# Decode's walk B: forgets summed and bias made two steps ahead, keys copied by two engines in turn, log forgets gathered once by page

**Profiler page.** The page is one execution under the profiler, slowest core; times in us unless marked ns, Lnnn a source line. Parts: engine busy times, 40 slices in busy tenths (PEclk is TensorE's granted clock), DMA queues, the critical chain, the costliest instruction groups (busy, mean ns, idle before and its releaser), DMA issues. The chain is left out here.

```text
span 4349.0 us, 59835 instructions
## 1 busy us (share of the span) xinstructions
PE 3825.8 (88%) x22300; PEld 3147.0 (72%) x22300; DVE 2360.4 (54%) x4585; ACT 1852.1 (43%) x2767; POOL 1092.6 (25%) x1047
## 2 busy tenths in 40 slices
PE   6999558888898988988887659799999999999997
PEld 5788435556666655555365448699999999999997
DVE  4333158878888888883254436433343443533533
ACT  3333235667677777765421111232332332332421
POOL 0222264555445544300767310000000000000000
PEclk9999767899999999999888779899999999999998
DMA  4333221000000000000867324444445444444441
GB/s 148 115 115 115 90 89 35 24 30 18 23 18 18 18 13 18 13 1 14 284 194 216 113 102 130 137 116 125 128 127 139 114 123 135 122 123 132 124 133 56
DMA packets 452073, 412.45 MB, mean 95 GB/s; under 512 B 25840, under 2 KB 404411, under 8 KB 451852
## 3 DMA queue, kind: packets, MB, share of 16 engines
q1 hardware_dynamic: 403460, 256.99, 20.8%
q0 software_dynamic: 48400, 152.64, 10.7%
HBM read 339.73 MB, written 69.69 MB: 94 GB/s over the span
## 5 line engine op out<-in xcount | busy, mean ns | idle before, releaser
L1650 PE MATMUL ff_ps<-ff_h_high,ff_w_high 128*128 128x412 f32 x1760 | 619.6, 352 | 25.3 <-DVE ff_w_low L1744 25.3
L1651 PE MATMUL ff_ps<-ff_h_low,ff_w_high 128*128 128x412 f32 x1760 | 615.8, 350 | 0.0
L1652 PE MATMUL ff_ps<-ff_h_high,ff_w_low 128*128 128x412 f32 x1760 | 613.4, 349 | 0.0
L1744 DVE TENSOR_TENSOR ff_w_low<-ff_w_raw,ff_w_high 128x2048 fp32r<-128x2048 f32 (+1 forms) x150 | 375.7, 2504 | 188.7 <-ACT ff_w_high L1699 188.6
L1699 ACT ACTIVATE ff_w_high<-ff_w_raw 128x2048 fp32r<-128x2048 f32 (+1 forms) x150 | 311.4, 2076 | 360.1 <-PE ff_ps L1652 357.9
L507 DVE TENSOR_SCALAR_CACHE_REDUCE at_ties<-at_scores,at_cand 128x272 f32<-128x272 f32 (+14 forms) x306 | 431.7, 1411 | 9.8
L1640 POOL DMA_DIRECT2D out_Y<-ff_y x20 | 10.7, 534 | 1542.2 <-DVE ff_y L1795 1542.2
L1118 ACT ACTIVATE at_pT_sb<-tr 128x512 f32<-128x512 f32 x544 | 301.9, 593 | 192.5 <-PE tr L976 191.2
L956 PE MATMUL S<-at_kbT,at_queries_b 73*128 73x512 f32 (+16 forms) x768 | 303.5, 533 | 63.5 <-DMA at_kbT<-dram_KTD 37.6
L1650 PEld LDWEIGHTS ff_ps<-ff_h_high,ff_w_high 128*128 128x128 f32 x1760 | 331.3, 188 | 28.1 <-issue 26.0
L976 PE MATMUL tr<-ident,at_probs 128*128 128x128 f32 x2176 | 319.5, 288 | 30.4 <-ACT at_pT_sb L1118 29.3
(11 more groups left out here) (381 smaller groups left out, 7569.1 us busy)
## 6 DMA issues: line engine op xcount, KB each, us to landing
ff_w_raw<-in_w_gate SPq DMA_DIRECT2D x110, 512.0 KB, 4.0
ff_w_raw<-in_w_up SPq DMA_DIRECT2D x110, 512.0 KB, 5.3
ff_w_raw<-in_w_down SPq DMA_DIRECT2D x80, 704.0 KB, 6.4
out_PN<-pn POOLq DMA_DIRECT2D x17, 1000.0 KB, 6.0
at_q_raw<-dram_QTA SPq DMA_DIRECT2D x124, 128.0 KB, 2.9
x_in<-in_x_rows SPq DMA_DIRECT2D x17, 512.0 KB, 3.6
dram_HN<-x_in POOLq DMA_DIRECT2D x17, 512.0 KB, 7.5
dram_QTA<-qaiT POOLq DMA_DIRECT2D x17, 512.0 KB, 5.3
```

The lines of the kernel that those rows point to most:

```text
L1650: pe.matmul(out, w_high[p][:, w], high, start=first, stop=False)
L1651: pe.matmul(out, w_high[p][:, w], low, start=False, stop=False)
L1652: return pe.matmul(out, w_low[p][:, w], high, start=False, stop=last)
L1744: v.tensor_tensor(w_low[p][:, 0:cols], w_raw[p][:, 0:cols], w_high[p][:, 0:cols].bitcast(F32), ALU.subtract).then_inc(w_low_done, 1)
```

**Timings so far.**

| what | value |
|---|---|
| median of 3 runs | 4355.48 us |
| the profiled execution: its own time | 4350.69 us |
| the profiled execution: its span | 4349.0 us |
| busy in the span: TensorE, VectorE, ScalarE, GpSimd | 88%, 54%, 43%, 25% |
| 2060 to 2090 us (decode's start): DMA, TensorE busy | 279 GB/s, 10.0 of 30 us |
| 2090 to 2177 us (walk I): DMA, TensorE busy, granted clock | 273 GB/s, 78.5 of 87 us, 0.99 |
| 2177 to 2295 us (walk B, first part): the same | 194 GB/s, 99.7 of 118 us, 0.89 |
| 2295 to 2390 us (walk B, second part): the same | 216 GB/s, 71.5 of 95 us, 0.86 |
| 2390 to 2455 us (walk B, last part): the same | 196 GB/s, 47.6 of 65 us, 0.82 |

**Task.**

```python
def fox_sample(qb, b_kv, lf, cache_b_kv, cache_b_logf, page_table, l):
    kv_past = cache_b_kv[l, page_table].reshape(db, past, 2, B_KV_HEADS, HEAD_DIM)
    lf_past = cache_b_logf[l, page_table].reshape(db, past, B_HEADS)
    n = jnp.cumsum(lf, axis=1)
    rev = lax.cumsum(lf_past, axis=1, reverse=True)
    rp = jnp.concatenate([rev[:, 1:], jnp.zeros_like(rev[:, :1])], 1)
    bias_past = n_q + rp...            # log forgets of all later keys
    lg_past = einsum(q, kv_past[:, :, 0]) * scale + bias_past
    ...
    p = softmax(concatenate([lg_past, lg_new], -1))
    return einsum(p[..., :past], kv_past[:, :, 1]) + einsum(p[..., past:], b_kv[:, :, 1])
```

**Patch.** Log forgets are no longer gathered per step and run of 4 keys. At the decode's start four gathers fetch whole pages (4 KB rows, 2 MB in all) into the ring's fourth buffer, which walk I uses last; one transfer stores them in page order in a DRAM scratch, and one plain transfer per step, issued by SyncE, loads a step's log forgets from there. The sums of log forgets, the product that adds the later ones, and the bias are made two steps ahead, after the products of the step. VectorE takes the peak of a step before the next step's key copies. The turned keys go through the two PSUM buffers in the order sequence 0, 4, 1, 5, ..., so that ScalarE and VectorE copy in turn. The gathers of group A's chosen rows signal in two halves. Some semaphores are merged.

```diff
 # SyncE
+            sp.wait_ge(lf_rows, 16 * 4)
+            sp.dma_start(LFD.rearrange("(q p) n -> p q n", p=P), kv[:, 3, 0:4, :]).then_inc(moved, 16)
+            sp.wait_ge(moved, 32)
+            for s in range(4):
+                load_lf(s)
...
+            for s in range(4, STEPS):
+                sp.wait_ge(lf_step, 4 * (s - 3))
+                load_lf(s)
 # GpSimd
+            pool.wait_ge(moved, 16)
+            for q in range(4):
+                gather(kv[:, 3, q, :], CACHE_LF, page_col[:, q:q + 1], lf_rows)
             pool.wait_ge(runs_done, 2)
             for c in range(4):
+                if c == 3:
+                    pool.wait_ge(moved, 32)
...
                     gather(kv[:, at, b, :], CACHE_B, runs_b[:, b, 15 - s:16 - s], b_here[at])
-                    gather(lf[:, at, b, :], CACHE_LF, runs_b[:, b, 15 - s:16 - s], b_here[at])
 # TensorE
                 for j in range(4):
-                    keys = kv[:, at, 4 * u + j, :]
+                    for u in range(2):
+                        keys = kv[:, at, 4 * u + j, :]
...
-            front(0)
+            add_later(0)
+            lay_bias(0)
+            turn_k(0)
             products(0, 0)
             products(0, 1)
+            add_later(1)
             for n in range(STEPS):
                 sums = slots(n)
                 if n + 1 < STEPS:
-                    front(n + 1)
+                    lay_bias(n + 1)
                 for k in sums[0:1]:
                     add_up(k)
                 if n + 1 < STEPS:
+                    turn_k(n + 1)
                     products(n + 1, 0)
+                for k in sums[1:2]:
+                    add_up(k)
                 turn_p(n)
                 if n + 1 < STEPS:
                     products(n + 1, 1)
-                for k in sums[1:2]:
-                    add_up(k)
+                if n + 2 < STEPS:
+                    add_later(n + 2)
                 weigh(n)
 # VectorE
             for n in range(STEPS):
                 sums = slots(n)
-                if n + 1 < 16:
-                    sum_lf(n + 1)
-                    make_bias(n + 1)
+                peak(n)
                 for k in sums[0:1]:
                     counts(k)
-                peak(n)
+                    decide(k)
                 if n + 1 < STEPS:
                     copy_keys(n + 1)
-                for k in sums[0:1]:
-                    decide(k)
                 for k in sums[1:2]:
                     counts(k)
                     decide(k)
+                if n + 2 < STEPS:
+                    sum_lf(n + 2)
+                    make_bias(n + 2)
                 for k in sums[2:3]:
                     counts(k)
                 update(n)
```

More of the change, by code:

```diff
@@ L1814, with decode @@
 BH = NB * HEADS
-def decode(nc, PN, PAGES, PAGE_ROW, CACHE_A, CACHE_I, CACHE_B, CACHE_LF, CONST, PMOD, PICK, OWN_KEYS, EXPAND, OWN, SEQS, SC, MT, keep):
+def decode(nc, PN, PAGES, PAGE_ROW, PAGE_COL, LFD, CACHE_A, CACHE_I, CACHE_B, CACHE_LF, CONST, PMOD, PICK, OWN_KEYS, EXPAND, OWN, SEQS, SC, MT, keep):
     ident, ones = keep["ident"], keep["ones"]
@@ L1835, in decode @@
         runs = sb("runs", [P, NB * (16 + 4)], I32)
+        page_col = sb("page_col", [P, NB * (PAST // PAGE) // P], I32)
         runs_b = runs[:, 0:NB * 16].rearrange("p (b c) -> p b c", b=NB)
@@ L1930, in decode @@
         const_here = sem("const_here")
+        lf_rows = sem("lf_rows")
         runs_done = sem("runs_done")
@@ L1935, in decode @@
         new_copied = sem("new_copied")
-        v_new_ps = sem("v_new_ps")
-        dots_ps = sem("dots_ps")
-        relu_new_done = sem("relu_new_done")
+        new_ps_done = sem("new_ps_done")
         state_set = sem("state_set")
@@ L1941, in decode @@
         b_here = [sem(f"b_here{p}") for p in range(4)]
-        a_here = sem("a_here")
+        lf_here = sem("lf_here")
+        a_here = [sem(f"a_here{half}") for half in range(2)]
         pick = sem("pick")
@@ L1982, in unit_k @@
         def unit_k(n, u, j):
-            return 1 + 4 * GROUPS_I + (8 * n + (2 * (n - 1) if n else 0)) + 4 * u + j
+            return 1 + 4 * GROUPS_I + (8 * n + (2 * (n - 1) if n else 0)) + 2 * j + u
         def unit_p(n, u):
@@ L2031, in _ @@
         def _(sp):
+            sp.dma_start(page_col[:], PAGE_COL).then_inc(moved, 16)
             sp.dma_start(pages, PAGES).then_inc(const_here, 16)
@@ L2039, in _, with load_lf @@
             sp.dma_start(sooner[:], SEQS[1]).then_inc(const_here, 16)
+            def load_lf(s):
+                c = 15 - s
+                if s:
+                    sp.wait_ge(lf_here, 16 * s)
+                of = LFD.rearrange("(b c k) n -> c b (k n)", b=NB, c=16)[c].rearrange("b (p n) -> p b n", p=P)
+                sp.dma_start(lf[:, s % 4], of).then_inc(lf_here, 16)
+            sp.wait_ge(lf_rows, 16 * 4)
[3 more added lines that the diff above has]
+                load_lf(s)
             sp.wait_ge(i_scored, GROUPS_I + 1)
             sp.dma_start(SC, scores).then_inc(moved, 16)
-            sp.wait_ge(moved, 16)
+            sp.wait_ge(moved, 48)
             sp.dma_start(spread[:], SC.rearrange("b (c n) -> (b c) n", n=SPLIT_W)).then_inc(moved, 16)
-            sp.wait_ge(moved, 32)
+            for s in range(4, STEPS):
+                sp.wait_ge(lf_step, 4 * (s - 3))
+                load_lf(s)
+            sp.wait_ge(moved, 64)
             sp.wait_ge(pv_done, 14)
@@ L2054, in _ @@
             sp.wait_ge(stored, 16)
-            sp.wait_ge(moved, 80)
+            sp.wait_ge(moved, 112)
         @block.gpsimd
@@ L2084, in _ @@
             for r in range(DIGIT):
-                gather(kv_a[:, r, :], CACHE_A, rows_a[:, r:r + 1], a_here)
+                gather(kv_a[:, r, :], CACHE_A, rows_a[:, r:r + 1], a_here[r // 8])
         @block.tensor
@@ L2109, in _ @@
                 ins = pe.matmul(po[:, u * P:(u + 1) * P], expand[:, u, :], new[:, VB:VB + P], start=True, stop=True)
-            ins.then_inc(v_new_ps, 1)
+            ins.then_inc(new_ps_done, 1)
             pe.wait_ge(cleared, 2)
@@ L2118, in _ @@
                 ins = pe.matmul(new_ps[rows, 2 + b // 4:3 + b // 4], q_b[:, b, :], kn_b[:, b:b + 1], start=True, stop=True)
-            ins.then_inc(dots_ps, 1)
-            pe.wait_ge(relu_new_done, 1)
+            ins.then_inc(new_ps_done, 1)
+            pe.wait_ge(new_copied, 9)
             pe.wait_ge(state_set, 2)
@@ L2167, in add_up, with add_later @@
                 pe.matmul(total, (sooner if k == BITS + 1 else same)[:], count[:], start=True, stop=True).then_inc(total_ps, 1)
-            def open_b(n):
+            def add_later(n):
                 pe.wait_ge(lf_step, 4 * (n + 1))
@@ L2174, in open_b, with lay_bias @@
                 pe.matmul(later_ps, ones[:], lf_later[:], start=False, stop=True).then_inc(later_done, 1)
+            def lay_bias(n):
                 pe.wait_ge(bias_done, n + 1)
@@ L2184, in open_b, with turn_k @@
                 ins.then_inc(bias_used, 1)
-            def turn_k(n, u):
+            def turn_k(n):
                 at = n % 4
-                pe.wait_ge(b_here[at], 16 * 2 * NB * (n // 4 + 1))
+                pe.wait_ge(b_here[at], 16 * NB * (n // 4 + 1))
                 for j in range(4):
-                    keys = kv[:, at, 4 * u + j, :]
-                    turn(unit_k(n, u, j), 4, lambda r: keys[:, r * 256:r * 256 + P])
+                    for u in range(2):
+                        keys = kv[:, at, 4 * u + j, :]
+                        turn(unit_k(n, u, j), 4, lambda r: keys[:, r * 256:r * 256 + P])
             def products(n, u):
@@ L2244, in _ @@
             pe.wait_ge(exp_done, STEPS)
-            pe.wait_ge(moved, 80)
+            pe.wait_ge(moved, 112)
             for part in range(4):
@@ L2261, in _ @@
             ins.then_inc(pick_ps, 1)
-            pe.wait_ge(a_here, 16 * DIGIT)
             pe.wait_ge(pick, RANK)
             for r in range(DIGIT):
+                if r % 8 == 0:
+                    pe.wait_ge(a_here[r // 8], 16 * 8)
                 ins = pe.transpose(S[0:HD, r // 4, (r % 4) * P:(r % 4 + 1) * P], kv_a[:, r, 0:HD], ident[:])
@@ L2312, in _ @@
             act.sem_inc(tr_copied, 1)
-            act.wait_ge(dots_ps, 1)
-            act.activation(relu_new[:], new_ps[:, 0:2], ACT.Relu, scale=HD ** -0.5 * HEADS ** -0.5).then_inc(relu_new_done, 1)
+            act.wait_ge(new_ps_done, 2)
+            act.activation(relu_new[:], new_ps[:, 0:2], ACT.Relu, scale=HD ** -0.5 * HEADS ** -0.5).then_inc(new_copied, 1)
             def relu_i(G):
@@ L2413, in _ @@
             v.memset(den[:], 1.0).then_inc(cleared, 1)
-            v.wait_ge(v_new_ps, 1)
+            v.wait_ge(new_ps_done, 1)
             v.tensor_copy(o[:], po[:, 0:256].rearrange("p (u n) -> p u n", u=2)).then_inc(state_set, 1)
-            v.wait_ge(dots_ps, 1)
-            v.wait_ge(relu_new_done, 1)
+            v.wait_ge(new_ps_done, 2)
+            v.wait_ge(new_copied, 9)
```

(30 more changed lines are left out.)

**Predicted.** Walk B was taken as bound by TensorE's step with its waits, then by GpSimd's gather issue. 4355 - 20 (gathers) - 7 (order) + 3 (start) = about 4331 us, expected between 4314 and 4347.

**Effect.** The edit saved 1.1% of the run time.

The median fell from 4355.48 to 4307.21 us (4306.57 to 4310.13, 3 runs): ratio 0.9892, 95% interval 0.9879 to 0.9906, some 48 us between the medians.

The account below looks back on a forecast made before the run.

Parts of the forecast that it names:

- The gathers: Walk B's late steps: GpSimd's 16 gather issues take 20.1 us a step; removing eight saves 7 x (20.3 - 17.5), about 20 us.
- The clock: TensorE's step in walk B: waits of 1.8 us (sums) and 0.5 us (bias) go, 2.3 us; no clock term.
- new waits of 1.7 us: TensorE's step in walk B: 1.3 us charged for ScalarE's exponentials and 0.4 us on the first search sum.
- The order: Walk B: sums and bias made two steps ahead leave about 0.5 us a step, some 7 us over fifteen steps.
- the turns: Key copies by turns in walk B: bring little, as a pair's round trip is bound by transpose plus copy either way.
- the exponentials: ScalarE in walk B: two exponentials, about 1.9 us with reads, no longer hide behind VectorE's copies; 1.3 us charged to TensorE.
- the first search sum: TensorE's step in walk B: 0.4 us charged, since the peak and its count now come just before it.
- The start: Decode's start: 2 MB of log forgets gathered ahead of the first index keys and stored back; about 3 us shows.

**Where the prediction failed, and where it held.**

**The main cause.** About half of the gain of 48 us was forecast. What the forecast left out is TensorE's clock: the waits that the change removes had kept it at 0.90 of full speed, and the products behind them ran slower for it. The gain has three parts, read from the first to the last peak of walk B (VectorE's maximum over a step's scores) as the kernels are taken one after the other: 276.1 us before; 253.1 with the gathers of log forgets changed alone (-23); 233.2 when TensorE was also kept busy with useless transposes in its wait, so that its clock stayed up (-20); 224.7 with the change whole (-8.5). The start (up to the first peak) costs 3.8 us more and the tail (behind the last) 2.0 less; together the decode is 49.7 us shorter. These are pieces of one profiled execution each. The medians of the same kernels fall by 16.0, 14.2 and 15.4 us (the last between two rounds of measurement); most of the difference is that the attention ahead of the decode, the same in all, ended at another time in each profiled execution.

**The gathers: right, 20 us forecast, 23 measured between the peaks.** GpSimd issues a gather each 1.25 us, 16 a step make 20.1 us, against a TensorE step of 17.5 us before; once its lead was gone it set the pace. With the log forgets gathered by page and nothing moved in a step, no step was slowed any more by a missing gather and the kernel took 4336.8 us. The Trainium skill, in "DMA: Bandwidth & Descriptors", section "SWDGE vs HWDGE vs iDMA", gives plain transfers to SyncE or ScalarE and leaves GpSimd what is irregular. The trace shows what that is worth here: one plain load from SyncE in place of eight issues takes 10 us a step off GpSimd.

**The clock: the step that failed.** The forecast took 2.3 us of waits out of TensorE's step, charged new waits of 1.7 us in their place, and kept 0.5 us a step, some 7 us in all. It priced a wait by its length and put nothing for the clock. But in the kernel before, the granted clock was 0.90 over most steps of 17.5 us. At two levels (2.4 and 1.2 GHz) this is a fifth of the step, 3.5 us, at half speed, so about 1.75 us lost in each step: the 16 products that lay the bias right behind the wait took 2.8 to 3.8 us instead of 2.0. After the change the clock is 1.00 in these steps and they take 15.3 us. Three runs show that this is cause and not company. With the page gathers and the old order the clock stayed at 0.90 and the steps at 17.4 us; with 16 useless transposes put into the wait, the same order ran at 1.00 and 16.0 us. And in the changed kernel with a wait of 2.6 us put back ahead of the bias, steps in which the clock held took 16.5 us, steps in which it fell 17.7 to 19.2 us, and the kernel 4347.6 us. The term left out was 20 us between the peaks, 14 between the medians; with it the sum would have been 4311 to 4317 us.

The rows for it were there: before the change the granted clock read 0.82 to 0.90 in walk B, and two neighbouring steps with the same waits in them took 15.9 us at a clock of 1.00 and 18.4 us at 0.81 (first sum to first sum; their bias products took 2.05 and 3.78 us). The windows of the two, kernel before:

```profile
2202.00:2218.00 16.00, 12.63 (x146) 9.33 (x146) 9.72 (x34) 4.16 (x11) 12.04 (x14) 1.00 0.68 204
2218.00:2236.00 18.00, 15.77 (x146) 12.07 (x146) 9.18 (x30) 4.38 (x11) 13.74 (x15) 0.81 0.71 211
```

The Trainium skill, in "TensorE: Matmul & The Clock Gate", section "HAM oscillation — how this bites in real kernels", tells of a kernel whose wait for data ahead of each tile brought the clock down anew in each. The trace agrees in kind, for waits on another engine of 1.8 and 0.5 us, with 0.90 in step after step; but the first of the two steps above, with the same waits, kept 1.00, and what tells such steps apart is not shown.

**The order: right in size, in part by luck.** About 7 us forecast; 8.5 us between the peaks lie between the old order with useless transposes in its wait and the whole change, 16.0 against 15.3 us a step. The step of 15.9 us before, at a clock of 1.00, says the same: 0.5 us a step at full clock. How much of it belongs to the early bias, to the earlier peak or to the copies by turns was not tried apart; a pair of key turns took 1.3 to 1.4 us before and after, so the turns brought little, as forecast. The new waits came to the 1.7 us that were charged, but the other way round, which is luck. For the exponentials 1.3 us were charged, yet in the step after 2289.9 us they end at 2299.48 us, within the 0.44 us that TensorE stands for the second search sum (until 2299.59); the first search sum was charged 0.4 us and costs 1.31.

**The start: right.** 3 us forecast for the 2 MB of log forgets ahead of the index keys, 3.8 us measured to the first peak. The 2 us at the tail were not forecast. The chosen rows that now signal in halves do not clearly bring them: the three kernels with halves took 108.1 to 109.7 us there, the three without 109.3 to 110.2.

**The parts don't add.** With the new order but the gathers left per step, the kernel took 4354.55 us, ratio 1.0002: the first steps ran at 15.3 us, GpSimd's lead was gone after four of them, and the rest ran at 20 us, with the clock down to 0.83 in some steps. The order, with the clock that it gives back, is worth about 30 us, but only on top of the gathers (4336.8 us without it, 4307.2 with it).

**What to carry to other kernels.**

Price a wait on TensorE by what runs behind it, too: compare the duration of the same products ahead of and behind it, and read the granted clock of one period, not of the whole stage. Where a queue runs ahead of its user, divide its issue time per period by the period first: a faster user only reaches the queue's pace sooner, so lift that limit in the same change. Whether a clock below 1.00 comes from a wait can be tested cheaply by filling the wait with idle work, before any order is changed.

**What the runs showed that was not expected.**

- More work made the kernel faster: 16 useless transposes a step, 14.2 us less in all.
- With a wait put back ahead of the bias, the same 2.59 us left the clock alone in one step and brought it down in the next (bias products of 2.02 and 3.75 us). The changed kernel's longest wait in a step, 1.31 us, left it at 1.00.
- More idle time in a step did not go with a lower clock: in the kernel before, TensorE stood 3.4 us in a step at 1.00 and 2.2 us in the next at 0.81 (16.0 less 12.6 us busy, 18.0 less 15.8).
- The DMA queues moved 284 GB/s in walk B after the change, with a mean share of 0.83, where 216 GB/s at 0.71 had looked like a limit: at that pace nobody had asked for more.
